# A softmax tail moved to ScalarE and GpSimd, with its own PSUM, and six weight slots instead of eight

### What is the reference?

```python
def one_block(qi):                       # 8 heads, 4096 latent + 256 context keys
    s = jnp.einsum('bqhd,bkhd->bhqk', qi, k, preferred_element_type=jnp.float32) * scale
    p = jax.nn.softmax(s, axis=-1)
    return jnp.einsum('bhqk,bkhd->bqhd', p.astype(v.dtype), v)
...
g = jax.nn.sigmoid(gate_in)              # gate_in: columns of h @ w_in
merged = g[..., :D_MODEL] * (attn_o @ w_br_attn) + g[..., D_MODEL:] * (sgu_o @ w_br_sgu)
x_new = x + g1 * (merged @ w_out)
...
a, b = jnp.split(h2 @ w_ffn_in, 2, axis=-1)
x_new = x_new + g2 * ((jax.nn.silu(a) * b) @ w_ffn_out)
```

### Which lines change?

Attention keeps two score buffers instead of three, and the freed PSUM becomes `pd`, the place of the denominator sums. ScalarE copies `po` to one of two buffers; GpSimd does the six steps on the sums and the final multiplication; ScalarE replaces the reciprocal by `exp(-ln(x))`; the partial sums are doubled. In the last stage the ring has six slots instead of eight, and `atb` and `sgb` have buffers of their own instead of lying inside `actT`.

```diff
--- before.py
+++ after.py
@@ -913,13 +913,17 @@
         Qr = [A.alloc([64, NOWN], BF16) for _ in range(2)]
         PT = [A.alloc([128, 1024], BF16) for _ in range(4)]
         rden = A.alloc([128, 1024], F32)
-        dacc = [A.alloc([128, 1024], F32) for _ in range(4)]
+        lnd = A.alloc([128, 1024], F32)
+        daccs = [[A.alloc([128, 1024], F32) for _ in range(4)] for _ in range(2)]
         dhi = A.alloc([128, 1024], BF16)
         dlo = A.alloc([128, 1024], BF16)
         dtmp = A.alloc([128, 1024], F32)
+        posb = [A.alloc([128, 1024], F32) for _ in range(2)]
         ats = [A.alloc([128, NOWN], BF16) for _ in range(2)]
-        ST = [PA.view(i * 4096, [128, 1024], F32) for i in range(3)]
-        po = PA.view(3 * 4096, [128, 1024], F32)
+        ST = [PA.view(i * 4096, [128, 1024], F32) for i in range(2)]
+        po = PA.view(2 * 4096, [128, 1024], F32)
+        pd = PA.view(3 * 4096, [128, 1024], F32)
+        qctr = 0
         for h in range(H):
             kb, vb, qn_, qr_ = KTh[h % 2], Vh[h % 2], Qn[h % 2], Qr[h % 2]
             S.dma(kb.ap, KT_d[h], reads=[("KT", h, tb) for tb in range(9)], writes=[kb.k()])
@@ -929,9 +933,12 @@
             ab = ats[h % 2]
             for qb in range(2):
                 q0 = qb * 1024
+                dacc = daccs[qctr % 2]
+                psb = posb[qctr % 2]
+                qctr += 1
 
                 def s_op(kt, kb=kb, qn_=qn_, qr_=qr_, q0=q0):
-                    pb = ST[kt % 3]
+                    pb = ST[kt % 2]
 
                     def f(e):
                         i = None
@@ -944,11 +951,10 @@
                         return i
                     S.pe(f, reads=[kb.k(), qn_.k(), qr_.k(), krot.k()], writes=[pb.k()])
                 s_op(0)
-                s_op(1)
                 for kt in range(NKT):
-                    if kt + 2 < NKT:
-                        s_op(kt + 2)
-                    pb = ST[kt % 3]
+                    if kt + 1 < NKT:
+                        s_op(kt + 1)
+                    pb = ST[kt % 2]
                     pt = PT[kt % 4]
                     S.act(lambda e, pb=pb, pt=pt, kt=kt, h=h: e.activation(out=pt.ap, in_=pb.ap, func=AF.Exp, scale=rk.ap[:, kt * H + h:kt * H + h + 1],
                                                                            bias=small.ap[:, 1:2]),
@@ -964,24 +970,26 @@
                     else:
                         S.dve(lambda e, pt=pt, da=da: e.tensor_tensor(out=da.ap, in0=da.ap, in1=pt.ap, op=ALU.add),
                               reads=[pt.k(), da.k()], writes=[da.k()])
-                S.dve(lambda e: e.tensor_tensor(out=dacc[0].ap, in0=dacc[0].ap, in1=dacc[1].ap, op=ALU.add), reads=[dacc[0].k(), dacc[1].k()], writes=[dacc[0].k()])
-                S.dve(lambda e: e.tensor_tensor(out=dacc[2].ap, in0=dacc[2].ap, in1=dacc[3].ap, op=ALU.add), reads=[dacc[2].k(), dacc[3].k()], writes=[dacc[2].k()])
-                S.dve(lambda e: e.tensor_tensor(out=dacc[0].ap, in0=dacc[0].ap, in1=dacc[2].ap, op=ALU.add), reads=[dacc[0].k(), dacc[2].k()], writes=[dacc[0].k()])
-                S.dve(lambda e: e.tensor_copy(out=dhi.ap, in_=dacc[0].ap), reads=[dacc[0].k()], writes=[dhi.k()])
-                S.dve(lambda e: e.tensor_tensor(out=dtmp.ap, in0=dacc[0].ap, in1=dhi.ap, op=ALU.subtract), reads=[dacc[0].k(), dhi.k()], writes=[dtmp.k()])
-                S.dve(lambda e: e.tensor_copy(out=dlo.ap, in_=dtmp.ap), reads=[dtmp.k()], writes=[dlo.k()])
-                pd = ST[0]
-
-                def f(e, pd=pd):
+                S.act(lambda e, psb=psb: e.activation(out=psb.ap, in_=po.ap, func=AF.Copy), reads=[po.k()], writes=[psb.k()])
+                d0, d1, d2, d3 = dacc
+                S.add("pool", lambda e, d0=d0, d1=d1: e.tensor_tensor(out=d0.ap, in0=d0.ap, in1=d1.ap, op=ALU.add), reads=[d0.k(), d1.k()], writes=[d0.k()])
+                S.add("pool", lambda e, d2=d2, d3=d3: e.tensor_tensor(out=d2.ap, in0=d2.ap, in1=d3.ap, op=ALU.add), reads=[d2.k(), d3.k()], writes=[d2.k()])
+                S.add("pool", lambda e, d0=d0, d2=d2: e.tensor_tensor(out=d0.ap, in0=d0.ap, in1=d2.ap, op=ALU.add), reads=[d0.k(), d2.k()], writes=[d0.k()])
+                S.add("pool", lambda e, d0=d0: e.tensor_copy(out=dhi.ap, in_=d0.ap), reads=[d0.k()], writes=[dhi.k()])
+                S.add("pool", lambda e, d0=d0: e.tensor_tensor(out=dtmp.ap, in0=d0.ap, in1=dhi.ap, op=ALU.subtract), reads=[d0.k(), dhi.k()], writes=[dtmp.k()])
+                S.add("pool", lambda e: e.tensor_copy(out=dlo.ap, in_=dtmp.ap), reads=[dtmp.k()], writes=[dlo.k()])
+
+                def f(e):
                     i = None
                     for hf in range(2):
                         e.matmul(pd.ap[:, hf * 512:(hf + 1) * 512], lhsT=onesb.ap, rhs=dhi.ap[:, hf * 512:(hf + 1) * 512], start=True, stop=False)
                         i = e.matmul(pd.ap[:, hf * 512:(hf + 1) * 512], lhsT=onesb.ap, rhs=dlo.ap[:, hf * 512:(hf + 1) * 512], start=False, stop=True)
                     return i
                 S.pe(f, reads=[onesb.k(), dhi.k(), dlo.k()], writes=[pd.k()])
-                S.dve(lambda e, pd=pd: e.reciprocal(out=rden.ap, in_=pd.ap), reads=[pd.k()], writes=[rden.k()])
-                S.dve(lambda e, ab=ab, q0=q0: e.tensor_tensor(out=ab.ap[:, q0:q0 + 1024], in0=po.ap, in1=rden.ap, op=ALU.mult),
-                      reads=[po.k(), rden.k()], writes=[ab.k(q0, q0 + 1024)])
+                S.act(lambda e: e.activation(out=lnd.ap, in_=pd.ap, func=AF.Ln), reads=[pd.k()], writes=[lnd.k()])
+                S.act(lambda e: e.activation(out=rden.ap, in_=lnd.ap, func=AF.Exp, scale=-1.0), reads=[lnd.k()], writes=[rden.k()])
+                S.add("pool", lambda e, ab=ab, q0=q0, psb=psb: e.tensor_tensor(out=ab.ap[:, q0:q0 + 1024], in0=psb.ap, in1=rden.ap, op=ALU.mult),
+                      reads=[psb.k(), rden.k()], writes=[ab.k(q0, q0 + 1024)])
             S.dma(atT_d[h], ab.ap, reads=[ab.k()], writes=[("atT", h)])
 
         if limit == 2:
@@ -989,13 +997,13 @@
             S.emit()
             return nc
         A.ptr = phase_base
-        alloc_slots(8)
+        alloc_slots(6)
         g1bc = A.alloc([128, D], F32)
         g2bc = A.alloc([128, D], F32)
-        hTb2 = A.alloc([128, 16, 512], BF16)
+        hTb2s = [A.alloc([128, 16, 512], BF16) for _ in range(1)]
         actT = A.alloc([128, 44, 512], BF16)
-        atb = A.view(actT.off, [128, 8, 512], BF16)
-        sgb = A.view(actT.off + 8192, [128, 8, 512], BF16)
+        atbs = [A.alloc([128, 8, 512], BF16) for _ in range(1)]
+        sgbs = [A.alloc([128, 8, 512], BF16) for _ in range(1)]
         mgT = A.view(actT.off + 16384, [128, 16, 512], BF16)
         xnew = A.alloc([128, 4, D], F32)
         xs2 = A.view(actT.off, [128, 4, D], BF16)
```

More of the change, by code:

```diff
@@ L1010, in build @@
             tsl = slice(tb * 512, (tb + 1) * 512)
+            hTb2, atb, sgb = hTb2s[0], atbs[0], sgbs[0]
             S.dma(hTb2.ap, hT_d[:, :, tsl].rearrange("j p t -> p j t"), reads=[("hT", tb)], writes=[hTb2.k()])
@@ L1026, in build, with f @@
                     cs_ = slice(nt * 128, (nt + 1) * 128)
-                    def f(e, w_ga=w_ga, w_gs=w_gs, w_ba=w_ba, w_bs=w_bs, cs_=cs_, p0=p0, p1=p1, p2=p2, p3=p3):
+                    def f(e, w_ga=w_ga, w_gs=w_gs, w_ba=w_ba, w_bs=w_bs, cs_=cs_, p0=p0, p1=p1, p2=p2, p3=p3, hTb2=hTb2, atb=atb, sgb=sgb):
                         i = None
@@ L1078, in build, with f @@
                     cs_ = slice(ft * 128, (ft + 1) * 128)
-                    def f(e, w_a=w_a, w_b=w_b, cs_=cs_, pa=pa, pb=pb):
+                    def f(e, w_a=w_a, w_b=w_b, cs_=cs_, pa=pa, pb=pb, hTb2=hTb2):
                         i = None
```

### What did one profiled run look like?

How to read it: one execution, slowest core, us unless ns; L and a number is a source line. 1 busy time by engine, 2 the same in 40 slices (tenths; PEclk the granted TensorE clock), 3 DMA queues, 4 the chain that set the end, 5 groups by cost and what they waited for, 6 DMA issues and landing times.

```text
span 6016.1 us, 60528 instructions; the slowest of 8 cores (5952.8 to 6016.1 us)
## 1 busy us (share of the span) xinstructions
PE 4575.8 (76%) x22013; PEld 1991.2 (33%) x22013; DVE 1703.2 (28%) x2099; ACT 1489.3 (25%) x1928; POOL 551.0 (9%) x543
## 2 busy tenths in 40 slices
PE   0115574755568888878698998889998899988998
PEld 0112333323332222222243443334443344433443
DVE  0003241425117777777311001110011210112101
ACT  0003423233655566655202000020000200002000
POOL 1110100000000000000011111111111111111110
PEclk9998786868678888888898999989999899998999
DMA  9992948666332100000799999999999999999996
GB/s 139 135 143 74 138 78 131 91 120 84 120 110 47 28 24 24 24 24 11 109 137 124 145 165 188 135 125 145 164 190 132 127 146 162 191 127 127 144 153 122
DMA packets 979667, 692.47 MB, mean 115 GB/s; under 512 B 66384, under 2 KB 911536, under 8 KB 969648
## 3 DMA queue, kind: packets, MB, share of 16 engines
q0 software_dynamic: 863024, 531.40, 71.2%
q1 hardware_dynamic: 116352, 157.19, 8.7%
HBM read 1162.18 MB, written 57.72 MB: 203 GB/s over the span
## 4 chain that ended last, share of the span: by engine, by line
PE 66%; DMA 15%; DVE 6%; ACT 5%; issue 5%; another core or an unknown queue 2%; POOL 0%; DVEq 0%; SPq 0%; ACTq 0%; POOLq 0%
PE psum L1083 10%; PE psum L1102 10%; PE psum L1085 10%; DMA arena<-w_mod 5%; DMA arena<-w_brs 4%; PE psum L942 4%; PE psum L939 3%; PE psum L1059 3%; PE psum L1031 3%; DMA arena<-w_in 3%; PE psum L958 3%; PE psum L1033 2%; ACT arena L626 2%; PE psum L660 2%; PE psum L959 2%
## 5 line engine op out<-in xcount | busy, mean ns | idle before, releaser
L953 ACT ACTIVATE arena<-psum,arena 128x1024 bf16<-128x1024 f32 x544 | 649.4, 1206 | 428.3 <-PE psum L942 370.0
L1083 PE MATMUL psum<-arena 128*128 128x512 bf16 x2816 | 646.7, 383 | 12.1 <-ACT arena L626 12.1
L1102 PE MATMUL psum<-arena 128*128 128x512 bf16 x2816 | 618.1, 383 | 41.5 <-DVE arena L1111 35.0
L1085 PE MATMUL psum<-arena 128*128 128x512 bf16 x2816 | 636.5, 379 | 0.0
L965 DVE TENSOR_TENSOR arena<-arena 128x1024 f32<-128x1024 f32 x480 | 583.6, 1225 | 163.6 <-ACT arena L953 161.0
L1090 DVE TENSOR_TENSOR arena<-psum,arena 128x512 bf16<-128x512 f32 x176 | 121.8, 692 | 1198.0 <-ACT arena L1089 1198.0
L939 PE MATMUL psum<-arena 128*128 128x512 bf16 x1088 | 342.9, 398 | 111.3 <-DVE arena L982 102.2
L155 POOL DMA_DIRECT2D arena<-w_f x264 | 266.1, 1012 | 1757.1 <-PE psum L1085 1168.0
L155 POOL DMA_DIRECT2D arena<-w_in x120 | 137.3, 1147 | 3008.4 <-PE psum L959 1443.7
L1102 PEld LDWEIGHTS psum<-arena 128*128 128x128 bf16 x2816 | 277.2, 99 | 382.4 <-issue 57.4
L1083 PEld LDWEIGHTS psum<-arena 128*128 128x128 bf16 x2816 | 277.6, 99 | 352.3 <-issue 26.8
(11 more groups left out here) (168 smaller groups left out, 4403.0 us busy)
## 6 DMA issues: line engine op xcount, KB each, us to landing
arena<-w_f POOLq DMA_DIRECT2D x264, 1024.0 KB, 22.9
arena<-w_in POOLq DMA_DIRECT2D x120, 1024.0 KB, 18.1
arena<-w_mod POOLq DMA_DIRECT2D x48, 1024.0 KB, 45.9
arena<-xk SPq DMA_DIRECT2D x48, 1024.0 KB, 7.3
arena<-w_out POOLq DMA_DIRECT2D x32, 1024.0 KB, 18.9
arena<-w_bra POOLq DMA_DIRECT2D x32, 512.0 KB, 20.4
arena<-w_brs POOLq DMA_DIRECT2D x32, 512.0 KB, 22.0
y<-arena SPq DMA_DIRECT2D x16, 1024.0 KB, 11.1
```

The costliest lines, as they stand in the source:

```text
L953: S.act(lambda e, pb=pb, pt=pt, kt=kt, h=h: e.activation(out=pt.ap, in_=pb.ap, func=AF.Exp, scale=rk.ap[:, kt * H + h:kt * H + h + 1], bia ...
L1083: i = e.matmul(pa.ap, lhsT=w_a[:, k, cs_], rhs=hTb2.ap[:, k, :], start=(k == 0), stop=(k == 15))
L1085: i = e.matmul(pb.ap, lhsT=w_b[:, k, cs_], rhs=hTb2.ap[:, k, :], start=(k == 0), stop=(k == 15))
L1102: i = e.matmul(PB[a * 2 + c2].ap, lhsT=actT.ap[:, f_, a * 128:(a + 1) * 128], rhs=w_w[:, fi, c2 * 512:(c2 + 1) * 512], start=(f_ == 0), st ...
```

### How long did it take before?

| what | value |
|---|---|
| profiled execution | 6017.66 us, span 6016.1 us (core 5) |
| PE, DVE, ACT, POOL busy | 76%, 28%, 25%, 9% of the span |
| exponentials L953 on ACT | 544, mean 1206 ns |
| chain that ended last | PE 66%, DMA 15%, DVE 6%, ACT 5% |
| DMA by GpSimd's queue | 531.40 MB, 71.2% of 16 engines' span |
| one gate step on PE (96 matmuls) | 20.7 us where nothing is waited for |
| PE idle before L1031, 2980 to 6016 us | 101.7 us, 80.4 of them on the load of `w_brs` |
| ACT table load | 1.3 us |

### What happened to the run time?

Change in run time: +2.9%.

The changed kernel is slower: its time is 1.0294 of the time before, with a 95% interval of 1.0244 to 1.0345. On the fastest run of before (6010.71 us) that is about 177 us. Runs of either kernel fall into a shorter group and one some 8% longer at a lower clock: the ratio compares the shorter ones, the medians (6219.76 us of 9 runs against 6387.49 us of 10) stand the other way because before has more of the longer ones, and cores 4 to 7 of the profiled execution after (clock about 0.80) are left aside.

The account below looks back on a forecast made before the run. TensorE was taken to set the pace in attention until a block ends, and DMA to be full in the last stage. +230 (gate steps) - 20 (buffers) - 85 (attention) gave about +130 us: 6590 us, range 6430 to 6740.

Parts of the forecast that it names:

- the likeliest of the three: Whole kernel: chances given were faster 0.17, same 0.31, slower 0.52.
- the loss in the last stage: Last stage: six slots instead of eight make gate steps wait for late weight loads, about +230 us.
- the gain in attention: Attention, end of each block: 4 to 7 us won per block, 60 to 110 us in all, summed as -85.
- The gate steps: Last stage: about 10 us standstill and 2 us low clock in each of 28 steps, less roughly 80 us: +230 us.
- The 20 us for the separate buffers: Last stage: separate buffers for the attention output win some 20 us back.
- two table loads of 1.3 us per block: Attention tail on ScalarE: perhaps two table loads of 1.3 us beside three passes of 1.2 us, about 7 us together.
- The six steps on GpSimd: Attention tail: if the chain takes 13 us, not the model's 8.5, denominator matmuls wait about 3 us.
- The DMA was taken for full: Last stage before: a step's last load lands 21.0 us after issue, behind a 20.7 us step, so DMA is already full.

Follow-up runs that it names:

- the attention part alone: The new attention with the last stage of the kernel before (eight slots, atb and sgb inside actT), against the kernel before: 0.9789 of its time (0.9727 to 0.9851).

### Why was the prediction right, and which of its terms were off?

**The main cause.** The kernel got slower because the ring of buffers for the weights went from eight slots to six while a gate step of the last stage (256 columns, 96 matmuls) takes four. With six, the last two loads of a step (`w_bra`, `w_brs`) find a free slot only when the step before has ended. TensorE then waits in 28 steps, 9.1 to 9.5 us in 20 of them and more in the rest: 295.0 us against 80.4 us before. The kernel before with nothing but six slots took 1.0532 of its time (1.0386 to 1.0679) and had 293.5 us of these waits. The changed kernel with the two loads sharing one slot, still six slots, took 0.9893 (0.984 to 0.9946) with 91.8 us of them. So these waits come neither from the number of slots as such nor from the separate buffers of the attention output, but from whether a whole next step fits behind the current one.

**The direction and the size.** The forecast was 6590 us on 6452.23 us, or +2.1%, and slower as the likeliest of the three; measured was +2.94% (2.44 to 3.45). Put on the same 6452 us that is about 6642 us, inside the range of 6430 to 6740. Both big terms, the loss in the last stage and the gain in attention, were real, and both were too small (+230 against +349 us and -85 against -127 us on the cores read). Their errors partly cancelled, and that the total came so near is luck to that extent.

**The gate steps: right.** The forecast was about 10 us of standstill and 2 us of low clock in each of 28 steps, less about 80 us that were there before, in all about +230 us. These terms add up to +256 us (28 times 12, less 80), so the forecast of the total was some 25 us lower than its own terms make it. Measured on the core read: 10.5 us of waits per step on average, +215 us in all, and +37 us for the first matmuls of the steps (298.9 us busy instead of 262.1; the granted clock was 0.91 over the stage instead of 0.95). That is +252 us.

**The rest of the last stage: missing.** The stage grew by 349 us on that core, and the forecast had no term for the feed-forward and the output projection. There the waits for `w_f` and `w_out` went from none to 46.1 and 15.1 us, and the first matmuls after them were busy 29 us longer. On cores 0, 1 and 3 the waits for `w_f` were 13.7, 16.1 and 46.4 us. With six slots as the only change they were at most 12.1 us on any core, and the stage took 3329 to 3335 us on six cores (on the other two the feed-forward's own matmuls were slower, 397 ns against 383), where the whole change took 3358 to 3418 us and the kernel before 3050 to 3070. So the ring alone accounts for some 260 to 285 us, and 25 to 90 us came only with the whole change. What causes them wasn't isolated. A reserve of three feed-forward steps instead of four can't be the whole reason, since the kernel with six slots alone had it too.

**The 20 us for the separate buffers: not seen.** The wait at the start of later token blocks, which ends with the last addition of the block before, is 11.8 us in three places in both kernels. The one wait for the attention output fell from 42.0 to 29.6 us, but with the attention part alone, where the buffers lie as before, it was 34 to 38 us as well, so this is not their doing. The last stage was longer with them than with six slots alone, as the numbers above show.

**Attention: direction right, size short.** The forecast was 60 to 110 us, counted as 85; attention took 127 us less, and with the attention part alone the kernel took 0.9789 of before (0.9727 to 0.9851). On the cores read, the waits before the scores fell by 84 us (111.3 to 27.6), those before the value matmuls by 12 and the one for the attention output at the end by 12. TensorE was busy 24 us less, at a granted clock of 0.92 over the stage instead of 0.86, and the waits before the denominators grew by 4 us. One step failed: two table loads of 1.3 us per block were set against the gain, and none came. Attention has a single table load of 1283 ns, ahead of its first exponential, in both kernels, and the logarithm and the exponential of the tail take 1.02 and 1.05 us. The Trainium skill, "ScalarE: Activation LUTs", section "Table sets: the hidden batching unit", lists one set that holds both functions, so that a logarithm followed by an exponential needs one load; with that set in place none is needed in a tail, and the trace agrees.

The six steps on GpSimd were guessed at 13 us and 3 us of standstill. They take 2.36 to 2.59 us for an addition or subtraction and 1.30 for a conversion on average, 12.3 us in all without the gaps. TensorE waits 57.7 us for them in 16 blocks, 15.0 us in one and 2.8 us on average in the others. What was not thought of is that they slow VectorE: its conversions beside them take 2251 ns on average instead of 691, and the exponentials wait 28.7 us for it. With the six steps on VectorE and the rest of the new attention kept, attention took 930 us instead of 1022 and the conversions 687 ns. So the gain does not come from the six steps on GpSimd, which give about 92 us of it back. It comes from the rest of the new tail. Before, the denominator sums lay in a score buffer, so that the next scores waited until the reciprocal (6.56 us in each of 16 blocks) had read them; after, they have their own PSUM, the reciprocal is gone and `po` is copied away. No run separates these three.

The Trainium skill, "SBUF — State Buffer", section "Who interferes with whom", says that VectorE shares one pair of ports with GpSimd, that its conversions may take the pair for a whole instruction, and that additions with two inputs in SBUF meet GpSimd's reads. The trace agrees in kind: beside GpSimd the conversions take from 678 ns (the shortest) to 2832 ns (the longest), and the additions take 1360 ns on average where they took 1262 with the six steps on VectorE. No run here shows the ports themselves.

### What carries over to other kernels?

Count a ring of buffers in steps of the loop that uses it, not in slots: with four loads per step, eight slots are a whole step ahead and six make the last two loads wait for the end of the step, which cost 10.5 us on average in 28 steps here. Before a slot is given up for room, look whether small loads can share one: putting two half-size loads together gave back 4% of the time with the same six slots, though it stayed 1% above the kernel with eight. When work is moved to GpSimd to relieve VectorE, read VectorE's own instructions beside it: 6.3 us of work per block moved away, and the conversions and additions that stayed took 8.9 us per block longer.

### What did the runs show of the hardware that was not expected?

- Beside GpSimd's work a 128x1024 conversion from bf16 to float32 on VectorE took 2251 ns on average (up to 2832) instead of 691; a float32 addition took 1360 ns on average instead of 1225, 11% more.
- After a standstill of about 9.2 us TensorE's granted clock was 0.50 (1.2 GHz), and the next 16 matmuls of 512 columns took 5.11 and 6.37 us in two places instead of 3.62.
- The DMA was taken for full in the kernel before, since the loads filled the time of a gate step; over its last stage 146 GB/s were moved. In the changed kernel the same loads moved at 196 to 200 GB/s in bursts, with idle stretches of 0 GB/s between them. What holds the rate down when the loads run on without a break wasn't tried.
